# Sample-group states laid out by half heads: one 4 KB run per partition instead of eight of 512 bytes

### What does this kernel compute?

```python
# states: (DEPTH, DEC_BATCH=128, 4 heads, 128, 128), float32, one set per head group
o = einsum('bhts,bhsv->bhtv', A, vb) + einsum('bhtd,bhdv->bhtv', qb * exp(b), S)
S_new = S * exp(b_last)[..., None] + einsum('bhsd,bhsv->bhdv', k_dec, vb)
...
xs = xs + ms
xs = xs + square(relu(rmsnorm(xs) @ w_up)) @ w_down
```

### Which lines change?

The arrays that hold the sample states in device memory get another order. Before, an array is [16 sequences, 4 heads, 128, 128], and a unit gathers, for each of 128 partitions, eight runs of 128 values (512 bytes). After, it is [4 heads, 2 halves, 128 partitions, 8 sequences, 128], so that a unit is one block of memory with one run of 4 KB per partition. The host reorders inputs and outputs. Sizes, order of issue, waits and everything on the compute engines are as before.

```diff
-    sret = din("sret", [16, 4, 128, 128])
-    shg = din("shg", [16, 4, 128, 128])
+    sret = din("sret", [4, 2, 128, 8, 128])
+    shg = din("shg", [4, 2, 128, 8, 128])
...
-    srs = dout("srs", [16, 4, 128, 128])
-    shs = dout("shs", [16, 4, 128, 128])
+    srs = dout("srs", [4, 2, 128, 8, 128])
+    shs = dout("shs", [4, 2, 128, 8, 128])
...
-                sp.dma_start(out=S0f[u % 5], in_=src[8 * half:8 * half + 8, h, :, :].rearrange("j p v -> p j v")).then_inc(d_s0[u % 5], 16)
+                sp.dma_start(out=S0f[u % 5], in_=src[h, half]).then_inc(d_s0[u % 5], 16)
...
-                sp.dma_start(out=dst[8 * half:8 * half + 8, h, :, :].rearrange("j p v -> p j v"), in_=S0f[u % 5]).then_inc(d_s1[u % 5], 16)
+                sp.dma_start(out=dst[h, half], in_=S0f[u % 5]).then_inc(d_s1[u % 5], 16)
...
+    halves = lambda s: np.ascontiguousarray(s.reshape(2, 8, 4, 128, 128).transpose(2, 0, 3, 1, 4))
+    joined = lambda s: s.transpose(1, 3, 0, 2, 4).reshape(16, 4, 128, 128)
```

More of the change, by code:

```diff
@@ L1516 @@
         m["x"] = np.ascontiguousarray(xc)
-        m["sret"] = np.ascontiguousarray(state_ret[0, 16 * c:16 * c + 16])
-        m["shg"] = np.ascontiguousarray(state_hgrn[0, 16 * c:16 * c + 16])
+        m["sret"] = halves(state_ret[0, 16 * c:16 * c + 16])
+        m["shg"] = halves(state_hgrn[0, 16 * c:16 * c + 16])
         in_maps.append(m)
@@ L1526 @@
     hg_p = np.stack([r["shp"] for r in rs], axis=0)[None]
-    ret_s = np.concatenate([r["srs"] for r in rs], axis=0)[None]
-    hg_s = np.concatenate([r["shs"] for r in rs], axis=0)[None]
+    ret_s = np.concatenate([joined(r["srs"]) for r in rs], axis=0)[None]
+    hg_s = np.concatenate([joined(r["shs"]) for r in rs], axis=0)[None]
     return (y_prompt.astype(f32), y_sample.astype(f32), ret_p.astype(f32), hg_p.astype(f32),
```

### What did one profiled run look like?

How to read it: one execution, slowest core, us unless ns; L and a number is a source line. 1 busy time by engine, 2 the same in 40 slices (tenths; PEclk the granted TensorE clock), 3 DMA queues, 4 the chain that set the end, 5 groups by cost and what they waited for, 6 DMA issues and landing times.

```text
span 989.0 us, 19956 instructions; the slowest of 8 cores (978.1 to 989.0 us)
## 1 busy us (share of the span) xinstructions
PE 892.0 (90%) x6959; PEld 541.9 (55%) x6959; DVE 450.4 (46%) x676; ACT 434.6 (44%) x776; POOL 284.3 (29%) x305
## 2 busy tenths in 40 slices
PE   0569988988999999799999999999989998899996
PEld 0427656766676776355446545654445444544762
DVE  3467765856667877511224113311344215632512
ACT  2226765856678867432115222421355125322321
POOL 0014543644444644222003200310145103620220
PEclk9769999999999999899999999999999999999999
DMA  8971999899940003947447934896479985996692
GB/s 264 337 260 30 131 116 132 116 113 127 130 98 23 24 3 132 331 142 269 144 164 242 301 133 168 246 311 229 170 224 285 281 275 157 270 303 208 231 316 113
DMA packets 60484, 186.62 MB, mean 189 GB/s; under 512 B 4386, under 2 KB 38306, under 8 KB 45220
## 3 DMA queue, kind: packets, MB, share of 16 engines
q1 hardware_dynamic: 59540, 166.47, 52.4%
q0 software_dynamic: 848, 18.88, 16.5%
HBM read 186.38 MB, written 36.70 MB: 226 GB/s over the span
## 4 chain that ended last, share of the span: by engine, by line
PE 70%; DMA 11%; issue 7%; ACT 5%; DVE 4%; POOL 1%; SPq 1%; DVEq 0%; ACTq 0%; POOLq 0%
PE ps L889 24%; PE ps L869 19%; PE ps L610 11%; DMA wf<-w_in 6%; PE ps L786 6%; PE ps L614 5%; DMA shs<-S0f 3%; DMA srs<-S0f 2%; POOL Sr L517 1%; ACT hT L1216 1%; DVE rt L1008 1%; PE ps L801 1%; ACT sq L1392 1%; DVE rt L1009 1%; DVE win L940 1%
## 5 line engine op out<-in xcount | busy, mean ns | idle before, releaser
L869 PE MATMUL ps<-h2T,wring 128*128 128x384 bf16 (+1 forms) x1536 | 247.9, 322 | 1.6 <-ACT h2T L1375 1.6
L889 PE MATMUL ps<-wring,aT 128*128 128x512 bf16 x1088 | 239.6, 379 | 0.0
L869 PEld LDWEIGHTS ps<-h2T,wring 128*128 128x128 bf16 x1536 | 150.9, 99 | 90.6 <-issue 8.1
L585 POOL TENSOR_TENSOR aT<-rl 128x384 bf16<-128x384 f32 (+1 forms) x96 | 80.3, 836 | 388.9 <-ACT rl L1384 388.5
L889 PEld LDWEIGHTS ps<-wring,aT 128*128 128x128 bf16 x1088 | 106.1, 98 | 126.1 <-issue 0.2
L610 PE MATMUL ps<-hT,win 128*128 128x128 bf16 x2176 | 142.8, 227 | 34.2 <-ACT hT L1216 13.4
L1384 ACT ACTIVATE rl<-ps 128x384 f32<-128x384 f32 (+1 forms) x192 | 89.9, 473 | 165.3 <-PE ps L869 164.8
L610 PEld LDWEIGHTS ps<-hT,win 128*128 128x128 bf16 x2176 | 133.7, 102 | 42.1 <-issue 41.4
L614 PE MATMUL ps<-win,hT 128*128 128x512 bf16 x544 | 134.4, 392 | 12.2 <-DVE win L940 12.2
L1131 DVE TENSOR_TENSOR aT<-rl 128x384 bf16<-128x384 f32 (+1 forms) x96 | 62.6, 660 | 121.2 <-ACT rl L1384 121.0
L614 PEld LDWEIGHTS ps<-win,hT 128*128 128x128 bf16 x544 | 50.7, 100 | 72.8 <-issue 20.3
(11 more groups left out here) (125 smaller groups left out, 1058.3 us busy)
## 6 DMA issues: line engine op xcount, KB each, us to landing
wring<-wu_s SPq DMA_DIRECT2D x48, 1024.0 KB, 5.2
wring<-wd_s SPq DMA_DIRECT2D x48, 1024.0 KB, 10.2
wf<-w_in SPq DMA_DIRECT2D x16, 1024.0 KB, 10.9
xt<-x SPq DMA_DIRECT2D x17, 512.0 KB, 12.3
Xb<-x SPq DMA_DIRECT2D x17, 512.0 KB, 9.5
y<-Xb SPq DMA_DIRECT2D x17, 512.0 KB, 8.2
wu_s<-w_up POOLq DMA_DIRECT2D x8, 1024.0 KB, 20.6
wd_s<-w_down POOLq DMA_DIRECT2D x8, 1024.0 KB, 26.3
```

The costliest lines, as they stand in the source:

```text
L585: g.tensor_tensor(out=aT[:, f, 0:n], in0=rl[m % 4][:, 0:n], in1=rl[m % 4][:, 0:n], op=ALU.mult).then_inc(g_aT, 1)
L869: mm = pe.matmul(ps[bank][:, 0:n], lhsT=wup[w % NR][:, kc, (f % 4) * 128:(f % 4 + 1) * 128], rhs=h2T[:, kc, 0:n], start=kc == 0, stop=kc == 7)
L889: mm = pe.matmul(ps[2 * l + half], lhsT=aT[:, 4 * q + f, l * 128:(l + 1) * 128], rhs=wdn[w % NR][:, f, half * 512:(half + 1) * 512], start ...
```

### How long did it take before?

| | before |
|---|---|
| median of 3 runs | 996.09 us (994.53 to 1115.03) |
| profiled execution, its own time | 990.55 us |
| span of its slowest core (7) | 989.0 us |
| spans of the 8 cores | 978.1 to 989.0 us |
| TensorE busy | 892.0 us (90%) |
| VectorE, ScalarE, GpSimd busy | 450.4, 434.6, 284.3 us |
| DMA, mean over the span | 189 GB/s, 186.62 MB in 60484 packets |

### What happened to the run time?

New time over old: 0.9944, so faster.

The changed kernel took 989.74 us (median of 5 runs, 988.25 to 1012.66) against 995.75 us before: a ratio of 0.9944, 95% interval [0.9929, 0.996], so 4 to 7 us less. In a second comparison, with more runs of both, the ratio was 0.9962 [0.9945, 0.9978].

What follows compares the result with a forecast made beforehand. TensorE was taken to bound the two feed-forward up stages that work on the sample states, though not full all the time. From 996.1 us, 2 to 3 us won gave 993.5 us, between 987 and 999 us.

Steps and rivals of the forecast that it cites:

- the change acts on transfers alone: State transfers: no compute instruction gets shorter, the same 512 KB moves each way, in 128 runs of 4 KB instead of 1024.
- TensorE's waits on the state work, 16.1 us, are the ceiling: Between 700 and 880 us, TensorE's waits for VectorE (10.4 us) and ScalarE (5.7 us) cap any gain on the states.
- the 10.4 us for VectorE: TensorE's wait while VectorE empties the update product's bank, 700 to 880 us: the order of VectorE's own work, so it stays.
- the wait of ScalarE for the loads: ScalarE's wait for the second group's states, 700 to 880 us: 3 times, 3.3 us in all, which can vanish.
- a store may win 3.3 us: State stores landing in 10.8 us may land like the result tile, 7.5 us, bringing the reload of the buffer forward equally.
- The strongest way to a slower kernel: States landing like the input tile, 2.9 us later in each of 11 reloads, all reaching TensorE: 32 us, 1,028 us; slower had chance 0.02.

### Why was the prediction right?

The prediction was 993.5 us, 2 to 3 us less than 996.1, within 2%. The kernel became faster by 4 to 7 us in the first comparison (995.75 to 989.74 us, ratio 0.9944 [0.9929, 0.996]) and by 2 to 5.5 us in a second one (0.9962 [0.9945, 0.9978]). The 2 to 3 us lie below the first and inside the second.

**The main cause.** A state in one 4 KB run per partition reaches its buffer earlier, so ScalarE casts it earlier and TensorE waits less for the cast in the two up stages that carry the sample states. With both kernels on one chip the loads landed in 5.7 instead of 6.5 us in the first (retention) group and 5.7 instead of 6.1 in the second (HGRN2) group (mean of the cores' medians); ScalarE's wait for them fell from 4.0 to 2.1 us per core and TensorE's wait for ScalarE from 6.0 to 4.0, in one execution each. The mean of the 8 cores' spans fell by 2.83 us over the runs (991.87 +- 0.44 to 989.04 +- 0.49). Two things show that the wait is the path. First, over the 64 cores of eight executions the length of the two stages follows TensorE's wait for the cast one to one, with 1.8 us more for each stretch at the lower clock and 0.3 us of scatter. Second, the two stages together changed in the traces as the mean core did in the runs: 2.5 us less in the trace and 2.83 in the runs with the whole change, 2.2 and 2.18 with the loads alone in long runs, 0.5 and 1.08 +- 1.0 with the stores alone. Two kernels were timed on another chip and are held against the same trace of the kernel before: with the reloads and stores cut to an eighth of their bytes ScalarE no longer waited for any reload, and it was 5.2 us less in the trace and 5.2 in the runs (989.86 to 984.63 us); with runs of 256 bytes nothing in the trace and 0.3 us more in the runs. So reduced state traffic was worth about 5 us in all, and the change took about half of that.

**That the change acts on transfers alone, and that TensorE's waits on the state work, 16.1 us, are the ceiling:** the first is right. The ceiling was not reached, and it leaves out what the clock can lose behind a wait. Of the 16.1 us, the 10.4 us for VectorE was said to stay, and it did: 10.5 us per core in every kernel that ran, also with hardly any state traffic.

**The term that was mis-sized** is the wait of ScalarE for the loads: "only 3 times, 3.3 us in all; that can vanish". It was read on one core of one execution, and it neither vanished nor was all. The same view had another 0.4 us for the first group. The same kernel in another execution showed 4.1 us for the first group and 2.1 us for the second on its slowest core; per core it was 4.0 us, and 2.1 us stayed after the change. By luck, the 2 to 3 us that the prediction made of it is the 2.8 us by which the mean core was faster.

**What the sum left out** is TensorE's clock. In the first sample up stage the granted clock was below 1.00 on 15 of 32 cores in the four kernels whose loads have short runs, and on 1 of 32 in the four whose loads have long runs; a granted clock of 0.97 in such a stage, a stretch at the lower of the two levels (1.2 instead of 2.4 GHz), goes with 1.6 us. Only part of this can come from the loads. On 10 of the 15 cores, and on the 1, such a stretch begins about 52 us into the stage, right behind a wait for the cast of 1.8 to 4.2 us. On 8 of the 15 (three have both) one begins about 8 us into it, right behind the first wait on VectorE, when no reloaded state has been used yet; waits on VectorE of that length stand there in every kernel. In the second stage such early stretches came in every kernel, on 5 of 8 cores with hardly any state traffic. That a shorter wait keeps the clock up was not tested by itself. By the traces on one chip it is the small part: 11 such stretches in the two stages before and 9 after, on 8 cores, are an estimated 0.4 us per core at 1.8 us each, where the wait is 2.0. In the first two traces, with 9 and 5 of them, it is 0.9 us beside 0.7 of the wait.

The metric is the slowest core, and that gained 3.5 +- 1.4 us where the mean core gained 2.8 +- 0.7, which is no clear difference. Why the first comparison gave 6 us stays open: its interval and that of the repetition overlap, and both hold 0.995.

**That a store may win 3.3 us and bring the reload forward by as much:** wrong. It was read from the second group's stores, 10.8 us, against the result tile's 7.5. The same view of before had the first group's stores, in the same short runs, already below that:

```profile
srs<-S0f SPq DMA_DIRECT2D x8, 512.0 KB, 7.1
```

A store of the second group took 10.2 us before and 10.7 us after on one chip, the first group's 7.6 and 6.9 us. The result tile's 7.5 us, taken as the measure, was no property of its run length: with its own 4 KB runs untouched its median went from 6.0 to 8.2 us over the cores of the execution before, and from 6.1 to 10.0 us after.

**The strongest way to a slower kernel,** that states in long runs would land like the input tile, 2.9 us later, did not come: the loads land earlier.

On the packets: in the trace's DMA records one of 512 bytes takes 27 ns and one of 4 KB takes 159 ns at the median, so a partition takes 216 ns in eight runs and 159 in one. Those medians overstate the saving, since many of the long packets take longer than that (a 4 KB packet took 203 ns in the mean after the change). Summed as they ran, packets of these two sizes kept each DMA engine busy for 151.3 us before and 141.4 after; the 9.8 us are 16% of the 60.9 us of the states' short packets. The Trainium skill, page "DMA: Bandwidth & Descriptors", section "Why small descriptors are slow (HBM only)", gives a fixed overhead of about 3 cycles per packet on 32-byte beats; an estimate from it is 19 cycles for 512 bytes and 131 for 4 KB, 14% less per partition. The trace agrees: 16% less in the sum, though 26% by the medians. But the time of the packets alone does not explain the time of the kernel: with sixteen runs of 256 bytes a partition takes 288 ns, 72 more than before, and the kernel was not measurably slower (1.0004 [0.9977, 1.0031]); TensorE's wait for the cast was not longer either, 5.6 us against 6.0.

**Where other savings went.** Short runs also held up the queue: SyncE's issues in the first sample up stage took 23.0 us per core before and 10.7 us after. Nothing came of it, because each reload stands behind the landing of its buffer's store: the wait for the retention stores grew from 25.9 to 40.7 us per core at the same time.

### What carries over to other kernels?

A change to a transfer is worth what the consumer waits for it, not what the transfer saves: take the wait of the engine that reads the buffer, on all cores, and not the median landing, which also counts the time behind other transfers. Where the slowest of several cores sets the time and stages scatter by microseconds, one core's waits are a sample; give the term as a mean of the cores with its spread. Then check it core by core: here the length of a stage followed the wait one to one, which a comparison of two slowest cores did not show. An issue queue that is freed gains only if what stands next in it is not waiting for a landing anyway.

### What did the runs show of the hardware?

- Issuing a transfer can be held up by the small runs of the one in front of it: a weight piece's issue took 2.96 us right behind a state's store in 512 byte runs, and 0.32 us behind one in 4 KB runs. With 256 byte runs all issues of the first sample up stage took 37.1 us per core, against 23.0 and 10.7.
- The packets took 18 ns for 256 bytes, 27 ns for 512 bytes and 159 ns for 4 KB at the median: 14, 19 and 26 bytes per ns.
- A granted clock of 1.00, 0.97 and 0.94 in the same stage with the same work went with 53.84, 55.43 and 57.20 us.
